# Squares added in pairs on GpSimd, and a pair of weight places taken from tile 62

## The diff under test

- GpSimd adds the squares of block k - 1 to those of block k, for odd k, and TensorE sums the 8 sums in two `sumsq` parts, not 16 blocks in four. The squares lie in 2 places for even blocks and 6 for odd blocks, as many bytes as before.
- Two double places were given out whole, one after tile 70 and one after tile 74. Now the first half of each is given after tile 62, as two single places for the two tiles of one transfer pair, each loaded by its own transfer, and the second halves after tile 74; from then on they are double again. The last bias table moves to the end of its buffer and leaves the first half free.
- The near rows are copied at tile 26 (18 before). The last bias table is loaded at 54.25 and no longer waits for tile 56; tables 0 and 1 are masked later, table 4 sooner; three turns lose their moved places.
- One semaphore counts the halo rows and the convolution's parameters together.

```diff
-SQ_RING = 8
+SQ_PASSING, SQ_SUMS = 2, 6
+SQ_PARTS = PAIRS // COL_GROUPS
-XQ_BEGIN, A_KEYS_END, C_SOFT_END, NAT_END, SOFT_END = 37, 50, 64, 56, 70
+XQ_BEGIN, A_KEYS_END, C_END, C_SOFT_END, SOFT_END = 37, 50, 62, 64, 70
...
-    ("sumsq", 1): 3.5, ("sumsq", 2): 9, ("sumsq", 3): 10.25,
+    ("sumsq", 0): 5.5, ("sumsq", 1): 11.25,
...
-    ("kturn", BLOCK["ak"], 0): 39, ("kturn", BLOCK["ak"], 1): 39.25, ("kturn", BLOCK["ak"], 3): 39.75, ("kturn", BLOCK["bkv"], 0): 53.25,
-    ("kturn", BLOCK["bkv"], 1): 53.75,
+    ("kturn", BLOCK["ak"], 3): 39.75, ("kturn", BLOCK["bkv"], 0): 53.25, ("kturn", BLOCK["bkv"], 1): 53.75,
...
+    ("near",): 26,
...
+    def square_place(k):
+
+        return SQ_PASSING + k // 2 % SQ_SUMS if k % 2 else k // 2 % SQ_PASSING
...
-    bias_b = [tensor(f"bias_b{n}", [4, B_KEYS], F32, a) for n, a in enumerate((halves[0], early_at + TILE))]
+    bias_b = [tensor(f"bias_b{n}", [4, B_KEYS], F32, a) for n, a in enumerate((halves[0], early_at + EARLY_SIZE - 4 * B_KEYS * 4))]
...
-    wide_places += [(SOFT_END, early_at + TILE, TILES), (MIX_END, keys_at + 4 * TILE, TILES)]
+    joined = [early_at + TILE, keys_at + 4 * TILE]
+    apart_places = [(C_END, joined), (MIX_END, [a + TILE for a in joined])]
...
     for i in range(WIDE_FROM, TILES, 2):
         double = min(p for p in wide_places if i + 2 <= p[2])
+        if apart_places and apart_places[0][0] < double[0]:
+            done, places = apart_places.pop(0)
+            for n, address in enumerate(places):
+                take(i + n, address, done, address)
+            if not apart_places:
+                wide_places += [(i + 2, a, TILES) for a in joined]
+            continue
...
+            elif kind == "xsplit" and step[1] % 2:
+                k = step[1]
+                both = x_sq[:, square_place(k)]
+                pool.wait_ge(x_squared, k + 1)
+                nc.gpsimd.tensor_tensor(both, both, x_sq[:, square_place(k - 1)], ALU.add).then_inc(sq_added, 1)
...
-                    pool.wait_ge(pair_done, NAT_END if step[1] == 5 else B_HALF_END)
+                    pool.wait_ge(pair_done, B_HALF_END)
...
-                if k >= SQ_RING:
-
-                    act.wait_ge(sq_summed, (k - SQ_RING) // COL_GROUPS + 1)
-                nc.scalar.activation(x_sq[:, k % SQ_RING], all_quarters(x_raw, k), ACT.Square).then_inc(x_squared, 1)
+                if k % 2 == 0 and j >= SQ_PASSING:
+
+                    act.wait_ge(sq_added, j - SQ_PASSING + 1)
+                elif k % 2 and j >= SQ_SUMS:
+
+                    act.wait_ge(sq_summed, (j - SQ_SUMS) // COL_GROUPS + 1)
+                nc.scalar.activation(x_sq[:, square_place(k)], all_quarters(x_raw, k), ACT.Square).then_inc(x_squared, 1)
...
-                pe.wait_ge(x_squared, COL_GROUPS * (part + 1))
+                pe.wait_ge(sq_added, COL_GROUPS * (part + 1))
...
-                    ins = nc.tensor.matmul(acc[rows, :], share[:], x_sq[:, (COL_GROUPS * part + g) % SQ_RING].rearrange("p t r -> p (t r)"),
-                                           start=part == 0, stop=part == KT // COL_GROUPS - 1)
+                    ins = nc.tensor.matmul(acc[rows, :], share[:], x_sq[:, square_place(2 * (COL_GROUPS * part + g) + 1)].rearrange("p t r -> p (t r)"),
+                                           start=part == 0, stop=part == SQ_PARTS - 1)
```

More of the change, by code:

```diff
@@ L166 @@
     ("hide",): 32.75,
[L167 to L170, removed]
+    ("bias_load", 0): 35.75, ("bias_load", 1): 35.75, ("bias_load", 2): 44.25, ("bias_load", 3): 49.75, ("bias_load", 4): 56.5,
+    ("bias_mask", 0, 0): 39.75, ("bias_mask", 0, 1): 40.25, ("bias_mask", 1, 0): 41, ("bias_mask", 1, 1): 41.75, ("bias_mask", 2, 0): 51.25,
+    ("bias_mask", 2, 1): 51.5, ("bias_mask", 3, 0): 53.25, ("bias_mask", 3, 1): 55, ("bias_mask", 4, 0): 61.25,
     ("scores", 0): 43.5, ("scores", 1): 43.75, ("scores", 2): 48, ("scores", 3): 48.75, ("scores", 4): 55.5, ("scores", 5): 55.5,
@@ L211, in program_steps @@
     put(4.25, ("bias_copy",))
-    for part, at in enumerate((0.75, 3, 8.5, 9.75)):
+    for part, at in enumerate((4.75, 10.5)):
         put(at, ("sumsq", part))
@@ L244, in program_steps @@
     for n, load, parts in ((0, B_HALF_END, (38.5, 39)), (1, B_HALF_END, (40, 41)), (2, 44.5, (49.5, 50.25)), (3, 48.75, (54, 55.25)),
-                           (4, 58, (63,)), (5, NAT_END, (60.5,))):
+                           (4, 58, (63,)), (5, 54.25, (60.5,))):
         put(load, ("bias_load", n))
@@ L527, in trunk_kernel @@
     v_c = tensor("v_c", [TT, HD], F32, keys_at + 24576)
-    x_sq = tensor("x_sq", [SQ_RING, TT, P], F32, keys_at)
+    x_sq = tensor("x_sq", [SQ_PASSING + SQ_SUMS, TT, P], F32, keys_at)
     ss_rows = tensor("ss_rows", [SEQ], F32, keys_at + 18432)
@@ L620, in trunk_kernel @@
     par_loaded, lam_loaded, table_loaded = sem("par_loaded"), sem("lam_loaded"), sem("table_loaded")
-    masks_loaded, resid_loaded, halo_loaded = sem("masks_loaded"), sem("resid_loaded"), sem("halo_loaded")
+    masks_loaded, resid_loaded, halo_and_conv_loaded = sem("masks_loaded"), sem("resid_loaded"), sem("halo_and_conv_loaded")
     bias_stored, stored = sem("bias_stored"), sem("stored")
     bias_loaded = [sem(f"bias_loaded_{g}") for g in ("a0", "a1", "c0", "c1", "b0", "b1")]
-    conv_loaded = sem("conv_loaded")
+    sq_added = sem("sq_added")
     pool_chain, dve_chain, consts = sem("pool_chain"), sem("dve_chain"), sem("consts")
@@ L904, in _ @@
                 for c in range(COLS):
-                    pool.dma_start(x_halo[HALO * c:HALO * (c + 1), :], xq[OWN:, c * BLK:(c + 1) * BLK]).then_inc(halo_loaded, 16)
-                pool.dma_start(conv_par[:], conv_in).then_inc(conv_loaded, 16)
+                    pool.dma_start(x_halo[HALO * c:HALO * (c + 1), :], xq[OWN:, c * BLK:(c + 1) * BLK]).then_inc(halo_and_conv_loaded, 16)
+                pool.dma_start(conv_par[:], conv_in).then_inc(halo_and_conv_loaded, 16)
             elif kind == "root2":
@@ L916, in _ @@
                 pool.wait_ge(x_ready, KT)
-                pool.wait_ge(sq_summed, KT // COL_GROUPS)
+                pool.wait_ge(sq_summed, SQ_PARTS)
                 for n, acts in enumerate((acts_hi, acts_lo)):
@@ L959, in _ @@
             elif kind == "ss_rows":
-                act.wait_ge(sq_summed, KT // COL_GROUPS)
+                act.wait_ge(sq_summed, SQ_PARTS)
                 copy(ss_rows[:], bank[uses[("ss",)][0][0]][:], ss_rows_ready)
@@ L1144, in _ @@
                 if s == 0:
-                    act.wait_ge(conv_loaded, 16)
+                    act.wait_ge(halo_and_conv_loaded, 16 * (COLS + 1))
                 for j in range(4):
@@ L1390, in _ @@
                 dve.wait_ge(pair_done, UP_AT)
-                dve.wait_ge(halo_loaded, 16 * COLS)
+                dve.wait_ge(halo_and_conv_loaded, 16 * (COLS + 1))
                 edge = x_halo[0:COLS * HALO, :]
@@ L1433, in _ @@
                 if s == 0:
-                    dve.wait_ge(conv_loaded, 16)
+                    dve.wait_ge(halo_and_conv_loaded, 16 * (COLS + 1))
                 for tap in (1, 0):
```

## What the kernel has to compute

```python
def rms_norm(x, g):
    xf = x.astype(jnp.float32)
    y = xf * lax.rsqrt(jnp.mean(xf * xf, axis=-1, keepdims=True) + EPS)
    return (y * g.astype(jnp.float32)).astype(x.dtype)

# x: (1, 512, 2048), DEPTH = 1, D_FF = 5632
h = rms_norm(x, norm1_g[l])
proj = h @ w_in[l]
...
oa = diff_attention(aq, ak, av, bias_a, lam, lam_init, a_subln[l])
ob = sliding_window_attention(bq, bk, bv, bias_b, b_sinks[l])
oc = dsa_attention(cq, ck, cv, ciq, cik, ciw, bias_c)
o = jnp.concatenate([oa.reshape(B, L, A_V), ob.reshape(B, L, B_Q), oc.reshape(B, L, C_Q)], axis=-1)
x = x + o @ w_out[l]
h = rms_norm(x, norm2_g[l])
g, u = jnp.split(h @ w_up[l], 2, axis=-1)
g = causal_dwconv(g, conv_w[l], conv_b[l])
x = x + (jax.nn.gelu(g, approximate=False) * u) @ w_down[l]
```

## Where the time went without the edit

| what | before |
|---|---|
| time, median of 3 runs | 647.45 us (lowest 647.4, highest 733.69) |
| the profiled execution's own time | 646.35 us |
| its span on the slowest core (core 4) | 644.5 us |
| spans of the 8 cores | 640.3 to 644.5 us |
| TensorE busy | 609.2 us (95%) |
| VectorE, ScalarE, GpSimd busy | 191.5, 168.1, 60.2 us |
| moved by DMA | 202.69 MB, mean 314 GB/s |
| shares of the chain that ended last | PE 82%, DMA 11%, DVE 3%, ACT 2% |
| chain, DMA of the down weights | 11% |
| granted TensorE clock, by core | 0.996 to 1.000 |

### Profiler output for the unedited kernel

How to read it: one execution, slowest core, us unless ns; L and a number is a source line. 1 busy time by engine, 2 the same in 40 slices (tenths; PEclk the granted TensorE clock), 3 DMA queues, 4 the chain that set the end, 5 groups by cost and what they waited for, 6 DMA issues and landing times.

```text
span 644.5 us, 7087 instructions; the slowest of 8 cores (640.3 to 644.5 us)
## 1 busy us (share of the span) xinstructions
PE 609.2 (95%) x2778; PEld 279.0 (43%) x2778; DVE 191.5 (30%) x416; ACT 168.1 (26%) x348; POOL 60.2 (9%) x87
## 2 busy tenths in 40 slices
PE   5999999999999999999999999999999999996764
PEld 3877678762248972223333333333333333331111
DVE  3676879846667300140110110111011011000000
ACT  5788632633357520010210111011011001000000
POOL 2001301263631020000000000000000000000000
PEclk9999999999999999999999999999999999999999
DMA  7999957599999699999999999999999999999995
GB/s 208 311 306 335 341 195 246 168 316 322 335 320 305 217 310 346 341 338 348 320 345 347 338 346 339 331 343 343 348 333 322 349 344 346 338 335 335 343 338 192
DMA packets 37883, 202.69 MB, mean 314 GB/s; under 512 B 4512, under 2 KB 11440, under 8 KB 16410
## 3 DMA queue, kind: packets, MB, share of 16 engines
q1 hardware_dynamic: 37146, 200.66, 92.7%
q0 software_dynamic: 704, 1.58, 1.2%
HBM read 201.65 MB, written 0.57 MB: 314 GB/s over the span
## 4 chain that ended last, share of the span: by engine, by line
PE 82%; DMA 11%; DVE 3%; ACT 2%; issue 1%; SPq 0%; DVEq 0%; ACTq 0%
PE bank L1658 24%; PE bank L1494 17%; DMA w_two<-in_w_down 11%; PE bank L1501 8%; PE bank L1479 6%; PE bank L1481 6%; PE bank L1480 6%; PE bank L1510 4%; PE bank L1561 2%; PE bank L1829 2%; PE bank L1774 2%; PE bank L1681 1%; DVE w_lo L1201 1%; DMA par<-in_par 1%; PE bank L1710 1%
## 5 line engine op out<-in xcount | busy, mean ns | idle before, releaser
L1658 PE MATMUL bank<-w_two,x2T 128*66 128x512 f32 x352 | 153.4, 594 | 0.0
L1494 PE MATMUL bank<-w_two,gated 128*64 128x512 f32 x344 | 78.9, 599 | 20.2 <-DMA w_two<-in_w_down 20.2
L1658 PEld LDWEIGHTS bank<-w_two,x2T 128*66 128x66 f32 x352 | 47.7, 138 | 104.2 <-issue 104.2
L1439 DVE SCALAR_TENSOR_TENSOR conv<-bank,conv_par,conv 128x64 f32<-128x64 f32 x88 | 18.9, 277 | 217.2 <-ACT conv L1148 216.8
L1494 PE MATMUL bank<-w_two,x2T 128*64 128x512 f32 x352 | 82.8, 602 | 0.0
L1479 PE MATMUL bank<-w_hi,acts_hi 128*128 128x512 f32 (+2 forms) x176 | 65.8, 374 | 1.1 <-DVE w_lo L1201 1.1
L1481 PE MATMUL bank<-w_hi,acts_lo 128*128 128x512 f32 (+2 forms) x176 | 64.8, 368 | 0.0
L1480 PE MATMUL bank<-w_lo,acts_hi 128*128 128x512 f32 (+2 forms) x176 | 64.6, 367 | 0.0
L1494 PEld LDWEIGHTS bank<-w_two,gated 128*64 128x64 f32 x344 | 22.7, 136 | 74.4 <-issue 37.7
L1201 DVE TENSOR_TENSOR w_lo<-w_raw,w_hi 128x1024 fp32r<-128x1024 f32 (+1 forms) x40 | 45.4, 1145 | 5.5 <-ACT w_hi L933 5.3
L933 ACT ACTIVATE g_nat<-bank,columns 66x512 f32<-66x512 f32 x11 | 7.5, 683 | 144.8 <-PE bank L1658 144.8
(11 more groups left out here) (224 smaller groups left out, 598.2 us busy)
## 6 DMA issues: line engine op xcount, KB each, us to landing
w_two<-in_w_up SPq DMA_DIRECT2D x88, 1024.0 KB, 21.7
w_two<-in_w_down SPq DMA_DIRECT2D x43, 1024.0 KB, 33.3
w_raw<-in_w_in SPq DMA_DIRECT2D x32, 512.0 KB, 17.6
w_two<-in_w_out SPq DMA_DIRECT2D x16, 1024.0 KB, 17.0
w_two<-in_w_q SPq DMA_DIRECT2D x12, 1024.0 KB, 9.7
w_two<-in_x_and_v SPq DMA_DIRECT2D x8, 1024.0 KB, 13.5
x_raw<-in_xT SPq DMA_DIRECT2D x7, 512.0 KB, 12.2
w_raw<-in_w_ckv SPq DMA_DIRECT2D x8, 328.0 KB, 12.4
```

The lines of the kernel that those rows point to most:

```text
L1439: ins = v.scalar_tensor_tensor(conv[:, j, :], window, cp[:, tap:tap + 1], conv[:, j, :], ALU.mult, ALU.add)
L1494: ins = nc.tensor.matmul(bank[b][OWN * k:OWN * (k + 1), :], lhs(k), tile_of(i)[:, k, :], start=first, stop=last)
L1658: ins = nc.tensor.matmul(bank[b][0:ROWS, :], x2T[:, 2 * j + part, :], tile_of(i)[:, part, :], start=j == 0 and part == 0, stop=j == PAIRS ...
```

## A guess before measuring

The end is set by when transfers stop lacking places, plus the bytes left at some 340 GB/s. 647.45 - 2.0 - 3.1 = 642.3 us, forecast as 643.0 for possible early-stage loss, range 639.5 to 647.0.

## On the chip

Change in run time: -0.16%.

| | before | changed |
|---|---|---|
| time, median of 18 runs | 647.89 us | 646.77 us |
| ratio to before, 95% interval | | 0.9984 [0.9976, 0.9992] |
| span of the profiled execution, slowest core (core 4 in both) | 644.5 us | 643.9 us |
| VectorE, GpSimd busy | 191.5, 60.2 us | 199.7, 74.8 us |
| VectorE busy in the first 60 us, mean of 8 cores | 35.0 us | 41.5 us |

The change makes the kernel 1.0 us faster (0.5 to 1.6 us by the interval), where I had forecast 4.5 us. Four of the 18 runs before and one of the changed kernel were slow ones (676.7 to 733.7 us), and the ratio is that of the fast runs alone.

The account below looks back on a forecast made before the run.

Parts of the forecast that it names:

- The limits: Up to about 220 us TensorE is busy and transfers lack places; afterwards the DMA share is about 1.00 to the end.
- First term: Early stage: two of four sums of squares leave TensorE's chain, 2.0 us gained, with GpSimd's additions running beside it.
- The strongest other side: Early stage: additions hold up ScalarE's and VectorE's splits, or TensorE waits for the sums; 0.9 us per addition gives 649.6 us.
- Second term: Places at tile 62, not 70: 1 MB, 3.1 us of transfer, moves into idle time of 205 to 220 us; none missing later.
- The moved masks, turns and near rows: Moved masks, turns and the later copy of the near rows lie off the path that sets the end; given nothing.

## Review

### Why the prediction missed

I forecast 643.0 us against 647.45 us, a gain of 4.5 us, from two terms. The measured gain is 1.0 us (ratio 0.9984 [0.9976, 0.9992]). The main cause is that GpSimd's eight additions hold VectorE back, so that the two sums that TensorE no longer makes bring nothing to the end; with the additions cut to almost nothing the kernel took 1.6 us less. The gain that is left is that of the place given out sooner, and that too is smaller than its bytes.

The two terms made 5.1 us, of which 4.1 us did not come. Measured apart, the squares' half lost 0.5 us (within the noise of no change) where I had 2.0 us of gain, and the half with the places, tables and masks gained 1.5 us where I had 3.1 us: 2.5 and 1.6 us short, together the 4.1 us.

**The limits: right as far as tested.** I said that the end is set by the moment at which the transfers stop being short of places, so that what TensorE saves or loses before it moves the end and what comes behind it does not. With the additions cut TensorE reached the first gate result of the up projection 2.1 us sooner than in the changed kernel (306.6 against 308.7 us) and the time fell by 1.6 us. From 240 to 600 us the DMA share is 1.00 in all kernels. That a saving behind that moment is worth nothing was not tested.

**First term, 2.0 us for two sums: the step that failed.** I wrote that the additions "run beside it, and I take them to keep pace". They do not delay the squares, but a VectorE split of x that meets an addition takes 1.82 us and not 0.75 us, and VectorE's busy time in the first 60 us rises from 35.0 to 41.5 us, 0.8 us for each of the 8 additions. VectorE feeds TensorE there, whose waits for it grow from 0.7 to 2.2 us. ScalarE's first copy of the index queries, the mark right behind that stage, came only 0.3 us sooner than before. With the additions cut to 4 elements a row it came 1.9 us sooner, and the waits were 0.8 us. Two more meetings of VectorE and GpSimd cost time later: a short GpSimd operation at the root of the a keys that came to lie behind VectorE's weight splits (1.05 us where it took 0.23 us; 0.8 us of wait on TensorE with the squares alone, 0.4 us in the changed kernel), and a GpSimd mask of a bias table beside VectorE's split of the probabilities (most of another 1.0 us). Together TensorE arrives 1.1 us late where I had it 2.0 us early. With the squares' change alone the kernel took 1.0007 of before [0.9998, 1.0016], no gain. The early loss is shown by the run with the additions cut; the two later ones are read from traces, and no run takes the first of them away.

**The strongest other side** was in part this very mechanism (the additions hold up ScalarE's and VectorE's splits, or TensorE waits for the two sums), at 0.9 us for each of 8 additions taken off the gain of both terms. VectorE's part came about, with 0.8 us each in its busy time, but TensorE lost only about 1.7 us of it by the copy of the index queries (57.5 us, where 2.0 us of saving would have given 55.8), or 1.1 to 1.2 us between kernels run in one session (57.0 and 57.1 us with full additions, 55.9 us with them cut). VectorE has idle time left in that stage to take up the rest: 13.8 us in all, in front of 8 of the 16 splits of x, by the waits of core 4.

**Second term, 3.1 us for the place at tile 62: right in kind, too large.** I had 1 MB of transfer, 3.1 us at 340 GB/s, move into the time of 205 to 220 us in which the DMA engines partly stand idle, and nothing lost for it later. The 3.1 us did move: 6.3 us idle with the squares' change alone, that is with the old places, and 2.8 us in the changed kernel, means of the cores. (The 7.0 us that I had read were those of core 4; the mean of the eight cores before is 4.8 us.) What failed is the sentence that "none is missing" after tile 70. The kernel before gets two places of 1 MB at tile 70 on top of the one that tile 70 itself frees, the changed one gets only one, and the next extra one comes at tile 74, some 10.7 us later on core 4. Timeline of SyncE's issues in the kernel before, core 4, three transfers at tile 70 and the extra one of tile 74:

```profile
215.46 0.33 SPq L758 DMA_DIRECT2D w_two<-in_w_out  x1
215.83 2.73 SPq L758 DMA_DIRECT2D w_two<-in_w_out  x1
218.60 0.43 SPq L758 DMA_DIRECT2D w_two<-in_w_up  x1
...
226.50 0.71 SPq L758 DMA_DIRECT2D w_two<-in_w_up  x1
```

and in the changed kernel, core 4, two transfers at tile 70 and the next extra one, in two halves, at tile 74:

```profile
217.31 0.33 SPq L770 DMA_DIRECT2D w_two<-in_w_out  x1
217.69 1.31 SPq L770 DMA_DIRECT2D w_two<-in_w_up  x1
223.28 0.33 SPq L770 DMA_DIRECT2D w_two<-in_w_up  x1
227.98 0.33 SPq L770 DMA_DIRECT2D w_two<-in_w_up  x1
228.35 0.43 SPq L772 DMA_DIRECT2D w_raw<-in_w_up  x1
228.83 0.43 SPq L774 DMA_DIRECT2D w_raw<-in_w_up  x1
```

Three transfers of 3.1 us make 9.3 us for the 10.7 us from 217.31 to 227.98 us, and the missing time shows as a DMA share of 0.70 at 225 to 230 us, where the kernel before has 1.01. The idle time from 220 to 230 us rose by 1.6 us on the mean of the cores, so 1.9 us of the 3.5 us taken out before stay; between the two halves run in one session it is 1.7 us (6.4 and 4.7 us idle from 205 to 230 us). The run with the places, tables and masks alone measured 1.5 us (0.9976 [0.9965, 0.9986]), with TensorE 0.3 us late.

**The moved masks, turns and near rows: not all off the path, as I had it.** The near rows are indeed copied at the same moment relative to their neighbours. (Of the turns two lost their moved places, as the diff shows, and not three.) The masks are not free: in the changed kernel VectorE's two splits of the probabilities, beside which a mask runs on GpSimd, take 2.12 to 2.96 us on all cores and not 1.33 to 1.35 us. With the last two tables loaded and masked at their old places they took 1.33 us again on five of eight cores. What that is worth in time stays open: 0.9972 [0.9963, 0.9981] of before, which overlaps the changed kernel's interval.

In sum, TensorE arrives 1.1 us later and the places give about 2 us, which leaves the 1.0 us measured.

### What to carry to other kernels

Work moved from a busy engine to an idle GpSimd is only free where VectorE has slack too: look for every VectorE operation with two inputs in SBUF that is released by the same event as the GpSimd operation, and price it at up to the sum of both (here 1.82 us for a split of 0.75 us beside an addition of 1.29 us). When a buffer is given out sooner, count the buffers and the transfer time between each later release as well: a place taken early is missing at the release where it used to come, and what is won is the difference of the idle times over the whole stretch, not the bytes. Where two halves of a change can be built alone, their ratios tell which half carries it; here the places, tables and masks brought 0.9976 and the squares 1.0007.

### What the runs showed that I had not expected

- VectorE and GpSimd hold each other back in both directions. GpSimd's operation on 128x32 takes 0.23 us where it starts 0.10 us ahead of VectorE's weight splits, and 1.05 us where it starts behind them; with the squares' change alone TensorE waits 0.8 us for what hangs on it. The order does not follow from how early the kernel gets there: it is flipped on all 8 cores of the four kernels with additions on GpSimd, full or cut, whose index queries are copied at 55.9 to 57.5 us, and in neither of the two without (57.7 and 57.8 us). Why is not shown.
- The cores no longer agree. In the changed kernel's profiled execution ScalarE's first copy of the index queries starts at 56.6 us on the four odd cores and at 58.0 to 58.8 us on the even ones; before, seven of eight lie between 57.3 and 58.1 us. TensorE waits 3.0 to 3.4 us for VectorE's weight splits in the first 60 us on the even cores and 1.0 to 1.5 us on the odd ones. On core 4 the early chain also waits for a transfer of x (9.94 us). Why the even cores are the later ones was not tested, and in the run with the squares alone the split by even and odd is not there.
